# Ranking layer 0's experts by load, and plain fp32 products with seven weight slots in both expert stages

### Which function is being tuned?

```
scores = sigmoid(h @ w_router); sel = scores + router_bias
best   = argmax over 4 groups of (sum of the group's two largest sel)
idx    = top 2 of sel inside that group
w      = scores[idx] / sum(scores[idx])
y_e    = (silu(h @ w_gate[e]) * (h @ w_up[e])) @ w_down[e]     # 1024x512, 1024x512, 512x1024
out    = sum over the two chosen e of w_e * y_e
x      = x + g2 * out
```

### Which lines change?

Layer 0: DVE counts for each expert how many have more tokens (`rank_experts`), and writes the experts' numbers by rank to `ids`. SP reads these 16 numbers into registers before its first expert load. The six experts with most tokens get a list of 128 slots each, the other ten share five lists as pairs of 64. The 11 lists alternate: full, pair, full, ..., full. Products are plain fp32; the rounding and splitting of the matrices on ACT and DVE is gone. Both layers: one common order of loads through seven slots: three `wslot`, one in z, one in hT and two of the arena; only the last (over the one-hot tables) waits for `ix`. The loops over experts are written out. `route_rest`, which works out where each token's result lies, moves from the end of layer 0's stage to its start, as in layer 1, and gets longer there.

```diff
+FULL = 6
+UNITS = ([(r,) for r in range(FULL)] + [(r, r + 1) for r in range(FULL, E, 2)],
+         [(r, r + 1) for r in range(0, E, 2)])
+TURNS = ([u for pair in zip(range(FULL), range(FULL, len(UNITS[0]))) for u in pair] + [FULL - 1],
+         list(range(len(UNITS[1]))))
+SLOTS = 7
...
+        pslot = [w_view(0), wide(z_flat[:, 0:4096]), wide(carve(9216, 4096)), w_view(1), w_view(2),
+                 wide(hT[:, :, :].rearrange("p k t -> p (k t)")), wide(carve(13312, 4096))]
+        PSLOT_OF_W = (0, 3, 4)
...
+            for t in range(len(TURNS[l]) + 1):
+                if t < len(TURNS[l]):
+                    loads += [(w, t, half) for w in ("w_expert_gate", "w_expert_up") for half in range(len(unit(l, t)))]
+                if t:
+                    loads += [("w_expert_down", t - 1, half) for half in range(len(unit(l, t - 1)))]
...
             lk(dve.tensor_copy(pos, bank[1][:, 0:ne]))
+            lk(dve.tensor_copy(r_len, bank[1][:, ne:ne + E]))
+            if S.l == 0:
+                rank_experts(dve, lk)
             lk(dve.scalar_tensor_tensor(out=posm, in0=pos, scalar=1.0, in1=mf, op0=ALU.add, op1=ALU.mult))
+            if S.l == 0:
+                by_rank(dve, lk, n)
...
+        def rank_experts(dve, lk):
+            pairs_of = [P, E, E]
+            lk(dve.scalar_tensor_tensor(out=r_key, in0=r_len, scalar=float(E), in1=cst("rank_e"),
+                                        op0=ALU.mult, op1=ALU.add))
+            lk(dve.tensor_tensor(r_pairs, r_key.unsqueeze(1).to_broadcast(pairs_of),
+                                 r_key.unsqueeze(2).to_broadcast(pairs_of), ALU.is_gt))
+            lk(dve.tensor_reduce(r_rank, r_pairs, AX.X, ALU.add))
+            lk(dve.tensor_tensor(r_perm, cst("iota")[:, 0:E].unsqueeze(2).to_broadcast(pairs_of),
+                                 r_rank.unsqueeze(1).to_broadcast(pairs_of), ALU.is_equal))
+            lk(dve.tensor_tensor(r_pairs[0:1], r_perm[0:1],
+                                 cst("rank_e")[0:1].unsqueeze(1).to_broadcast([1, E, E]), ALU.mult))
+            lk(dve.tensor_reduce(r_key[0:1], r_pairs[0:1], AX.X, ALU.add))
+            lk(dve.tensor_scalar(r_key[0:1], r_key[0:1], -1.0, float(E), ALU.mult, ALU.add))
+            dve.tensor_copy(ids[:, :], r_key[0:1]).then_inc(s_ids, 1)
+        def by_rank(dve, lk, n):
+            for j in range(n):
+                ins = dve.tensor_tensor(r_moved[:, j * E:(j + 1) * E, :], r_perm,
+                                        r_posm[:, j * E:(j + 1) * E].unsqueeze(1).to_broadcast([P, E, E]), ALU.mult)
+            lk(ins)
+            lk(dve.tensor_reduce(r_ranked, r_moved, AX.X, ALU.add))
+            lk(dve.tensor_scalar(r_ranked, r_ranked, -1.0, None, ALU.add))
...
+        def ranked_one_hots(dve, j):
+            for r0, r1, c in ((0, FULL, P), (FULL, E, P // 2)):
...
+                if l == 0:
+                    sp.wait_ge(s_ids, 1)
+                    expert_of = [sp.value_load(ids[0:1, r:r + 1], min_val=0, max_val=E - 1) for r in range(E)]
+                for at, (w, t, half) in enumerate(LOADS[l]):
+                    s, n = expert_load(l, w, t, half)
+                    r = unit(l, t)[half]
+                    if at >= SLOTS:
+                        sp.wait_ge(p_used[s], n - 1)
+                    elif s == SLOTS - 1:
+                        sp.wait_ge(*S.at("ix", len(tiles(l))))
+                    elif l and s in PSLOT_OF_W:
+                        wait_block_used(l, len(ORDER[l]) + PSLOT_OF_W.index(s))
+                    elif l and s == SLOTS - 2:
+                        sp.wait_ge(*S.at("lg", 1))
+                    elif l:
+                        sp.wait_ge(*S.at("mt", 2 * len(tiles(l))))
...
-                                pe.matmul(bank[2 + j][:, :], xgT_hi[:, k, :], hi[:, cs], start=k == 0, stop=False)
-                                pe.matmul(bank[2 + j][:, :], xgT_lo[:, k, :], hi[:, cs], start=False, stop=False)
-                                ins = pe.matmul(bank[2 + j][:, :], xgT_hi[:, k, :], lo[:, cs], start=False,
-                                                stop=k == KD - 1)
...
+                    n = P // len(w)
+                    for half in range(len(w)):
+                        rows = slice(half * n, (half + 1) * n)
+                        ins = pe.matmul(dst[rows, :], lhs[:, k, rows], rhs(w[half][0]), start=first, stop=last)
...
+                turn_rows(0)
+                unit_gate_up(0)
+                turn_rows(1)
+                turn_act(0)
+                for t in range(1, last + 1):
+                    unit_gate_up(t)
+                    unit_down(t - 1)
+                    if t < last:
+                        turn_rows(t + 1)
+                    turn_act(t)
+                unit_down(last)
```

More of the change, by code:

```diff
@@ L56 @@
 MWIDE = 4 * BLK
-QUARTERS = 4
-STEPS = 3 * QUARTERS
 def constants():
@@ L387, in trunk, with wide @@
[L387 to L402, removed]
+        def wide(v):
+            return v.rearrange("p (k n) -> p k n", k=KD)
@@ L403, in pair_done, with loads_in, expert_load, used_by @@
+        def loads_in(l, s):
+            return sum(at % SLOTS == s for at in range(len(LOADS[l])))
+        def expert_load(l, w, t, half):
+            at = LOADS[l].index((w, t, half))
+            s = at % SLOTS
+            return s, at // SLOTS + 1 + (loads_in(0, s) if l else 0)
+        def used_by(l, w, t):
+            s, n = expert_load(l, w, t, len(unit(l, t)) - 1)
             return p_used[s], n
@@ L1179, in _ @@
                     pe.wait_ge(*S.at("ohr", n + 1))
-                    for e in range(n_lists(l)):
+                    for e in range(len(UNITS[l])):
                         ins = pe.matmul(bank[2 + n][:, 2 * e:2 * e + 2], ohb[n % 2][:, e * P:(e + 1) * P],
@@ L1242, in turn_act, with unit_weights @@
                     ins.then_inc(S["at"], 1)
-                def turn(e):
-                    gate_up(e)
-                    turn_rows(e + 1)
-                    down(e - 1)
-                    turn_act(e)
-                def pair_weights(w, p):
+                def unit_weights(w, t):
                     out = []
-                    for half in range(2):
-                        s, n = pair_load(w, p, half)
+                    for half in range(len(unit(l, t))):
+                        s, n = expert_load(l, w, t, half)
                         pe.wait_ge(p_full[s], 16 * n)
@@ L1257, in pair_weights, with unit_product @@
                     return out
-                def pair_product(dst, lhs, rhs, w, k, first, last):
-                    for half in range(2):
-                        rows = slice(half * HD, (half + 1) * HD)
+                def unit_product(dst, lhs, rhs, w, k, first, last):
+                    n = P // len(w)
+                    for half in range(len(w)):
+                        rows = slice(half * n, (half + 1) * n)
                         ins = pe.matmul(dst[rows, :], lhs[:, k, rows], rhs(w[half][0]), start=first, stop=last)
@@ L1609, in _ @@
+                last = len(TURNS[l]) - 1
+                read_rows(0)
+                unit_tanh(0)
+                read_rows(1)
+                unit_act(0)
+                for t in range(1, last + 1):
+                    unit_tanh(t)
+                    unit_y(t - 1)
+                    if t < last:
+                        read_rows(t + 1)
+                    unit_act(t)
+                unit_y(last, ysb_last)
                 act.wait_ge(*S.at("ye", 2 * (last + 1)))
-                act.dma_start(y_dram[last * P:(last + 1) * P, :], ysb_last).then_inc(S["ylast"], 16)
+                act.dma_start(y_dram[TURNS[l][last] * P:(TURNS[l][last] + 1) * P, :], ysb_last).then_inc(S["ylast"], 16)
@@ L2065, in _ @@
+                last = len(TURNS[l]) - 1
+                read_rows_d(0)
+                route_rest(dve, lk, l, T)
+                unit_activate(0)
+                read_rows_d(1)
+                for t in range(1, last + 1):
+                    unit_activate(t)
+                    unit_y_d(t - 1)
+                    if t < last:
+                        read_rows_d(t + 1)
+                unit_y_d(last, ysb_last)
                 barrier("dve", dve)
```

433 lines of the change are left out of this document (124 added, 309 removed).

### What did one profiled run look like?

How to read it: one execution, slowest core, us unless ns; L and a number is a source line. 1 busy time by engine, 2 the same in 40 slices (tenths; PEclk the granted TensorE clock), 3 DMA queues, 4 the chain that set the end, 5 groups by cost and what they waited for, 6 DMA issues and landing times. The chain is left out here.

```text
span 1519.3 us, 16465 instructions
## 1 busy us (share of the span) xinstructions
PE 1190.2 (78%) x6143; PEld 818.0 (54%) x6143; DVE 732.9 (48%) x1260; ACT 578.9 (38%) x1024; POOL 158.3 (10%) x245
## 2 busy tenths in 40 slices
PE   3399889959997748989999934979798658887771
PEld 0285445548886547767887714745586523223330
DVE  0436654433324557879998946475455520000002
ACT  1233444423322216767787823445454200000001
POOL 1111131300000000100110020212100000000001
PEclk9599999979999858999999976989899768988995
DMA  9422577832322217999999971410153359999992
GB/s 341 158 91 111 229 266 302 296 147 83 140 81 76 87 49 259 397 345 389 403 404 389 388 265 36 146 56 1 56 203 134 134 205 426 427 425 429 427 396 98
DMA packets 59447, 353.12 MB, mean 232 GB/s; under 512 B 4896, under 2 KB 6960, under 8 KB 39920
## 3 DMA queue, kind: packets, MB, share of 16 engines
q1 hardware_dynamic: 46032, 300.39, 50.5%
q0 software_dynamic: 13056, 50.74, 8.9%
q10 hardware_dynamic: 288, 1.05, 0.2%
HBM read 335.28 MB, written 16.88 MB: 232 GB/s over the span
## 5 line engine op out<-in xcount | busy, mean ns | idle before, releaser
L925 PE MATMUL bank<-rounded 128*128 128x512 f32 (+2 forms) x560 | 214.5, 383 | 39.5 <-DVE rounded L1656 35.4
L1991 DVE TENSOR_TENSOR rounded<-wslot,rounded 128x1024 fp32r<-128x1024 f32 x188 | 219.7, 1220 | 27.4 <-ACT rounded L1537 26.4
L926 PE MATMUL bank<-rounded 128*128 128x512 f32 (+2 forms) x560 | 212.9, 380 | 0.0
L927 PE MATMUL bank<-rounded 128*128 128x512 f32 (+2 forms) x560 | 212.7, 380 | 0.0
L1656 DVE TENSOR_TENSOR rounded<-wslot,rounded 128x512 fp32r<-128x512 f32 (+1 forms) x176 | 114.5, 659 | 203.0 <-ACT rounded L1338 203.0
L1537 ACT CAST rounded<-wslot 128x1024 fp32r<-128x1024 f32 x188 | 189.2, 1054 | 58.6 <-DMA wslot<-in_w_expert_down 23.1
L1338 ACT CAST rounded<-wslot 128x512 fp32r<-128x512 f32 (+1 forms) x176 | 103.8, 595 | 243.3 <-PE bank L927 220.3
L1263 PE MATMUL bank<-wslot,arena 128*64 128x512 f32 x480 | 160.7, 668 | 29.2 <-DMA wslot<-in_w_expert_up 12.4
L925 PEld LDWEIGHTS bank<-rounded 128*128 128x128 f32 x560 | 108.1, 193 | 61.9 <-POOLq L316 18.5
L1263 PE MATMUL bank<-arena 128*64 128x512 f32 x288 | 111.5, 664 | 17.5 <-DMA arena<-in_w_expert_down 5.1
L926 PEld LDWEIGHTS bank<-rounded 128*128 128x128 f32 x560 | 108.3, 193 | 19.3
(11 more groups left out here) (224 smaller groups left out, 1621.2 us busy)
## 6 DMA issues: line engine op xcount, KB each, us to landing
wslot<-in_w_expert_gate SPq DMA_DIRECT2D x27, 2048.0 KB, 10.6
wslot<-in_w_expert_up SPq DMA_DIRECT2D x26, 2048.0 KB, 11.3
wslot<-in_w_mod SPq DMA_DIRECT2D x24, 2048.0 KB, 8.3
wslot<-in_w_expert_down SPq DMA_DIRECT2D x24, 2048.0 KB, 11.1
wslot<-in_w_in SPq DMA_DIRECT2D x12, 2048.0 KB, 9.3
arena<-in_w_expert_down SPq DMA_DIRECT2D x7, 2048.0 KB, 17.6
arena<-in_w_expert_up SPq DMA_DIRECT2D x6, 2048.0 KB, 12.9
y_rows<-arena POOLq DMA_DIRECT2D x22, 512.0 KB, 10.9
```

Of the source, the lines that this page charges most:

```text
L925: pe.matmul(dst, hi(k, i), w_hi[:, 0:n], start=k == 0, stop=False)
L926: pe.matmul(dst, lo(k, i), w_hi[:, 0:n], start=False, stop=False)
L927: ins = pe.matmul(dst, hi(k, i), w_lo[:, 0:n], start=False, stop=k == kn - 1)
L1991: dve.tensor_tensor(lo, wslot[part][:, q * D:(q + 1) * D], exact(hi), ALU.subtract).then_inc(S["dl"], 1)
```

### How long did it take before?

| what | us |
|---|---|
| median of 3 runs | 1517.12 (1516.77 to 1517.67) |
| the profiled execution, its own time | 1521.14 |
| its span, first to last instruction | 1519.3 |
| layer 0, first transposes of gathered rows to the copy of the last down product | 570.28 to 887.38 |
| layer 1, the same | 1233.04 to 1488.35 |

### What happened to the run time?

The kernel now needs 3.3% less time.

The changed kernel takes 1467.9 us (median of 4 runs, 1464.17 to 1474.32); the kernel before, beside it, 1516.94. The ratio is 0.9673, with a 95% interval of 0.9638 to 0.9708. Forecast were 1470 and a range of 1458 to 1496. The profiled execution took 1474.32 us, span 1472.7, at a granted clock of 0.883 (before: 1521.14, 1519.3, 0.89).

The account below looks back on a forecast made before the run. PE was taken to bound layer 0 (transfers 1.3 us behind), transfers layer 1. Gains of 35 and 12 us, 47 in all, take the profiled 1521.1 to 1474, or the median 1517.1 to 1470; range 1458 to 1496.

Parts of the forecast that it names:

- The bound: Before the change, PE sets layer 0's pace with transfers 1.3 us behind; transfers bound layer 1.
- Work of PE: Layer 0: each list, full or pair, costs PE 22.7 us; 11 lists 249 us, where 296 stood.
- The sign named for a bound by transfers: Layer 0: pairs of lists near 49 us where transfers bound them (21 MB).
- Bytes and rate: Layer 0: 115.3 MB at 427 GB/s take 270 us; 392 GB/s is only what PE asked for.
- (a): Rival, 15%: layer 0's transfers stay near their own rate, 400 GB/s; stage ends at 870, total 1488.
- rival (d): Slower, 4%: layer 0's mean rate falls below 359 GB/s and the change loses; at 350, total 1525.
- The start: Layer 0: register loads 9.6 us, index list 3.5 us later paid in full, first gather 11.7; PE starts 11 us later.
- The sum of layer 0: Stage ends at 852, not 887.4, gaining 35 us; includes some 7 us waiting for a gather behind small loads.
- rival (b): Rival, 10%: waits for matrices bring half clock in layer 0; PE's 249 us become 277, total 1483.
- What hides: Layer 0: `route_rest` on DVE, 10 us, hides behind the first gate and up products, 14 us and more.
- Layer 1: Two more early matrices save 9.8 us, the first gather 2.4, end unchanged; gain 12, bounds 8 and 15.
- The total: Whole kernel: gains of 35 and 12 make 47; profiled execution 1474, median 1470.

Follow-up runs that it names:

- run 4: Changed kernel, but SP loads each expert's number into a register just before that expert's first transfer, not all 16 ahead: 1461.35 us, ratio 0.9626.
- run 5: As run 4, with SP also holding back its fourth transfer until the first gather has landed: 1467.05 us, ratio 0.9667.
- run 6: Changed kernel, with SP reading all 16 expert numbers twice ahead of its first transfer: 1478.4 us, ratio 0.9746.
- run 7: Changed kernel, with 16 layer 0 lists of 128 slots, one expert each, and no pairs: 1568.97 us, ratio 1.0337.
- after: The changed kernel itself, as profiled against the kernel before: median 1467.9 us, ratio 0.9673.
- run 8: Changed kernel, but SP takes the experts' order from constants and sends its first six transfers without waiting for ranks: 1459.74 us, ratio 0.9611.
- run 2: Changed kernel with five slots in layer 1 again, seven kept in layer 0: 1489.97 us, ratio 0.9822.
- run 10: Changed kernel with only the next layer's small loads moved behind layer 0's last gather and store, registers as changed: 1467.56 us, ratio 0.9648.
- run 9: As run 4, with the next layer's small loads moved behind layer 0's last gather and store: 1464.05 us, ratio 0.9629.
- run 11: As run 9, but with the small loads behind the gathers of results on POOL's queue: 1458.77 us, ratio 0.9625.
- run 1: The changed kernel again, with no edit: 1474.87 us, ratio 0.9719.
- run 3: Changed kernel with five slots in layer 0, seven kept in layer 1: 1478.96 us, ratio 0.9754.
- run 12: The kernel of run 4 again, beside run 11 on the same chip: 1463.57 us, ratio 0.9668.

### Why was the prediction right, and where it was not?

**The bound.** It held: layer 0 was PE's, is now the transfers'. Runs 4 to 6 show that by experiment, not only by the share: the expert loads take about 250 us whenever PE starts. As forecast the two lie close, and run 4 leaves PE 0.9 us of waits for matrices.

**Work of PE.** 22.7 us a list forecast, 22.7 to 22.8 measured; run 7 (22.5 for one expert) confirms both the price and that it is nearly the same for one expert as for a pair. The sign named for a bound by transfers, near 49 us for two lists, holds on average: nine lists from 602.71 to 827.32 make 49.9 for two. It isn't spread evenly: most lists run at PE's 22.7, and three take the waits. Eight matmuls of 512 columns took 7.03 to 7.13 as the rows had it.

**Bytes and rate, rivals (a) and (d).** 427 GB/s were chosen over 392, and 425 to 428 is what the full slices show. That the 392 was demand and not a limit stays argued. Run 7, where PE is busy 237 of 240 us and transfers wait for it, shows that a share near one doesn't mean full rate: 0.92 at 350 GB/s, against 1.01 at 427 in after. The Trainium skill, "DMA: Bandwidth & Descriptors", section "Bandwidth", reports 425 GB/s for a large load and says that its figures are of one core with its pair's other core idle; this trace agrees, with 427. The limit of 358 from its "Specifications", on which rival (d) drew, did not apply to this single core.

**The start.** Ranks 3.4 us after the counts forecast, 3.3 measured; 16 register loads 9.6 forecast as a middle between 0 and 19, 9.16 measured (560.64 to 569.80), 0.57 each. The Trainium skill, "DMA: Bandwidth & Descriptors", section "Latency and other measured facts", has about 600 ns as the floor of a `tensor_load`. The 0.57 here and run 6's 0.54 lie near it. That 16 loads take 9.16 us and 32 take 17.85 shows that they do not overlap. The index list came 3.1 us later in place of 3.5; the first gather took 11.0 us in place of 11.7. The forecast said the later index list is "paid in full". The runs speak against it, though none moved the list alone: in run 6 PE starts 6.4 us earlier and the stage is longer. What is paid is the later first transfer.

**The sum of layer 0.** 298.7 us from counts to last copy forecast, 301.35 measured; gain 32.7 in place of 35. Transfers started half a microsecond earlier, after the counts, than forecast, and PE one; from PE's first transposes to the end it took 274.7 us in place of 271. There stand 10.8 us of waits for matrices, and half clock behind them, rival (b)'s mechanism at a few microseconds instead of its 28: the list's own time of 22.7 grew to 27.7, 29.9 and 30.1 three times. The forecast's wait of 7 us for a gather behind the small loads did not occur in after (13.7 less the first 13.0 leaves 0.7) and did in runs 4 and 8 (7.3, 6.8); in after PE was held up elsewhere. So the sum had that term in a place where the transfers left none of it.

**What hides.** `route_rest` took 9.3 us (586.65 to 595.96) and was done as the gate product ended, at about 596: hidden, with nothing to spare.

**Layer 1, the step that was mis-sized.** 12 us forecast, with bounds of 8 and 15; 17.0 measured, outside the bounds, and 16.8 when run 2 took it back. The 9.8 us for two matrices stand. The gather was to gain 2.4 and gained 3.7 (11.67 to 7.93). The step that failed is the clock, which the sum had at nothing: it has no term for it in the first product, and says of the last one "The end is unchanged". PE runs at half clock from the first transposes on, 1233.04 before and 1199.82 after; the granted clock rises some 8.9 us later before and 5.6 us later in after, and the first slot is free after 12.9 us (1245.95) and 11.3 (1211.10): 1.6 us. The last down product took 8.78 us before, at 0.81 granted, and 7.09 in after, at 1.00: 1.7 us. 9.8 + 3.7 + 1.6 + 1.7 is 16.8.

That part of the clock can't be credited to the slots. Runs 5, 7, 8 and 10 have after's layer 1 and the late rise and slow last product of before, and take 253.9 to 254.3 us, 13.4 to 13.8 less than before. The 9.8 us and their gathers (8.0 to 8.4 us in place of 11.7) make 13.1 to 13.5 of that. At the same clock the change is thus worth 13.4 to 13.8 us in layer 1, near the forecast and inside its bounds; the other 3.4 us of after's 17.0 are the clock's.

**The total.** -2.3 in layer 0 and +5.0 in layer 1 (3.4 of it the clock's) partly cancel, and +4.0 of unrelated time came ahead of A. By the stages alone the kernel gained 50.6 in place of 47; the profiled sum met the forecast of 1474 by that offset, which is luck, not by its terms being exact.

### What carries over to other kernels?

When two resources are within a few per cent of each other, find which one binds by shifting one against the other: here the expert loads took about 250 us whether PE started 0.9 us before the first of them or 22.3 after it, and of 8.7 us of delay of the first transfer 6.8 showed. A value needed from the chip to address a transfer should be loaded just ahead of that transfer, never all values in a row (9 us of 302). And a moved transfer is judged by the whole way to the next stage, since what it no longer blocks and what it blocks now are on the same queue (runs 9, 10 and 11).

### What did the hardware show that I had not expected?

**The same work ahead of A takes different times.** A lay between 548.2 and 558.6 us in the profiled executions. The router's stretch shows it: timelines of PE after, with the granted clock of one stretch, then of run 2.

```profile
532.51 3.43 PE L982 MATMUL bank<-wr,hT 128*128 128x16 f32 x16
...
542.53 6.85 PE L982 MATMUL bank<-wr,hT 128*128 128x16 f32 x32
```

```profile
535.00:540.00 5.00, 5.00 (x26) 5.00 (x25) 1.52 (x2) 1.17 (x2) 0.53 (x1) 0.50 0.54 215
```

```profile
528.84 1.86 PE L983 MATMUL bank<-wr,hT 128*128 128x16 f32 x16
...
534.35 5.84 PE L983 MATMUL bank<-wr,hT 128*128 128x16 f32 x32
```

```profile
530.00:535.00 5.00, 5.00 (x46) 4.91 (x45) 3.06 (x3) 1.97 (x4) 1.06 (x2) 1.00 0.40 152
```

Sixteen products take 3.43 us at 1.2 GHz (0.50 granted) and 1.86 at 2.4 GHz (1.00), with PE fully busy in both, and before the stretch PE had idled 10.9 us in both. Together with a start 3.4 us apart (528.49 and 525.05) that makes up the 9 us between A at 557.3 and 548.2. Which level is granted, and what delayed the start, stays open.

**Gathers of one size take very different times, by what is ahead of them.** 0.524 MB landed in 4.6 us with nothing outstanding (run 6), 7.0 in run 8 and 7.9 in layer 1 after, each behind one matrix, 11.0 to 11.7 with two or more matrices outstanding, and 28 behind the small loads on its own queue (run 4).

**Layer 1's stage comes in two lengths, and PE's clock tells them apart.** 250.6 to 251.0 us in after and runs 1, 3, 4, 6, 9, 11 and 12; 253.9 to 254.3 in runs 5, 7, 8 and 10, with the same code for layer 1. Busy time by stretch, from 5 to 8 us behind the stage's first transposes and over its last down product, in the kernel before, in after and in run 5:

```profile
1238.04:1241.04 3.00, 3.00 (x10) 0.74 (x8) 1.85 (x12) 0.00 (x0) 0.00 (x0) 0.50 0.29 108
1479.47:1488.47 9.00, 8.78 (x32) 3.17 (x32) 0.12 (x1) 0.12 (x1) 0.00 (x0) 0.81 0.09 36
```

```profile
1204.82:1207.82 3.00, 3.00 (x14) 0.94 (x12) 1.85 (x12) 0.00 (x0) 0.00 (x0) 0.90 0.23 90
1432.99:1441.99 9.00, 7.09 (x32) 2.64 (x32) 0.12 (x1) 0.50 (x2) 0.54 (x1) 1.00 0.17 67
```

```profile
1194.49:1197.49 3.00, 3.00 (x10) 0.74 (x8) 1.85 (x12) 0.00 (x0) 0.00 (x0) 0.50 0.23 91
1425.74:1434.74 9.00, 8.78 (x32) 3.15 (x32) 0.12 (x1) 0.12 (x1) 0.00 (x0) 0.81 0.09 37
```

All eight short stages have the pattern of after, a last down product of 7.09 us at 1.00; all four long ones that of run 5, 8.78 at 0.81. The kernel before and run 2, both with five slots in layer 1, have the slow one too. Part of the difference at the start is a gather of 8.4 us in place of 7.9 (run 5). What decides between the two patterns stays open, and so does whether five slots always give the slow one: there are only two traces of them.
